# A hybrid decoder layer on eight cores: weight casts started earlier and spread, products signalled by half, the last row block in halves, and a new order on every engine

### What does this kernel compute?

```python
def reference(x, c, ...):
    c_act = jax.nn.silu(c)
    mod = c_act @ w_ada[l] + b_ada[l]
    sh1, sc1, gt1, sh2, sc2, gt2 = ...
    h = rmsnorm(x, norm_mix_g[l]) * (1.0 + sc1) + sh1
    x_rnn, y_rnn, u_pool, g_a, g_b = split(h @ w_in[l])
    xr = causal_conv(x_rnn, conv_w[l], conv_b[l])          # width 4
    hr = rg_lru(xr, ...)          # h_t = a_t h_(t-1) + sqrt(1 - a_t^2) (i_t x_t)
    branch_a = (jax.nn.gelu(y_rnn) * hr) @ w_branch_a[l]
    pooled = multiscale_pool(u_pool, w_pool[l], b_pool[l], pool_scale[l])
    branch_b = pooled @ w_branch_b[l]
    merged = sigmoid(g_a) * branch_a + sigmoid(g_b) * branch_b
    x = x + gt1 * (merged @ w_out[l])
    h = rmsnorm(x, norm_mlp_g[l]) * (1.0 + sc2) + sh2
    ff = jnp.square(jax.nn.relu(h @ w_up[l]))
    x = x + gt2 * (ff @ w_down[l])
    return rmsnorm(x, final_g)
```

### What was edited?

- The signal of GpSimd's product (weigh) is given after each of its two halves of 128 channels, and each scan waits for its own half; the counts of the other wait are doubled.
- The casts of the MLP weights start behind the fifth pair's product (weigh(4)) instead of the ninth's, and are put mostly in twos between the products up to weigh(30).
- The square of the last row block is taken in two halves, the first while the last matmuls run. The product with the final gain goes to another buffer and no longer waits for the norm; a third operation on VectorE then multiplies by the reciprocal root.
- All the written-out lists (TensorE, ScalarE, VectorE, GpSimd, SyncE) are laid out anew. Matmuls, evictions and loads are the same in number and shape. Among other things each gate_b(m, c) is now followed by branch_b(m, c), the windows of a pool tile stand together, and store_mb and load_late come in another order. The last part of the TensorE list has mix_out and transpose2 placed anew.

The diff is cut; the lists of the other engines are changed in the same manner.

```diff
@@ -443,101 +443,108 @@
             project_x(1, 0)
             project_x(1, 1)
             gates(0, 0)
+            gates(0, 1)
             project_x(2, 0)
-            gates(0, 1)
             project_x(2, 1)
             gates(1, 0)
             project_x(3, 0)
+            gates(1, 1)
             project_x(3, 1)
-            gates(1, 1)
-            transpose(1, 0)
-            transpose(1, 1)
             gates(2, 0)
-            transpose(1, 2)
-            transpose(1, 3)
             gates(2, 1)
+            for k in range(0, 4):
+                transpose(1, k)
+            gates(3, 0)
             for k in range(4, 8):
                 transpose(1, k)
-            gates(3, 0)
             project_x(4, 0)
             project_x(4, 1)
+            merge_u(0)
+            merge_u(1)
+            project_x(5, 0)
+            merge_u(2)
+            project_x(5, 1)
             transpose(2, 0)
             transpose(2, 1)
-            project_x(5, 0)
-            transpose(2, 2)
-            transpose(2, 3)
-            project_x(5, 1)
-            for k in range(4, 8):
+            gates(3, 1)
+            for k in range(2, 8):
                 transpose(2, k)
-            for k in range(0, 4):
+            for k in range(3, 6):
                 merge_u(k)
-            gates(3, 1)
-            for k in range(4, 11):
+            project_x(6, 0)
+            merge_u(6)
+            merge_u(7)
+            gates(4, 0)
...
@@ -603,101 +605,97 @@
             u_half(2, 2, 1)
             u_half(2, 3, 0)
             u_half(2, 3, 1)
-            project_x(14, 0)
-            project_x(14, 1)
-            branch_b(1, 5)
-            gate_b(1, 7)
-            gates(12, 1)
-            branch_b(1, 6)
-            transpose(8, 0)
-            gates(13, 0)
-            transpose(8, 1)
-            project_x(15, 0)
-            transpose(8, 2)
-            project_x(15, 1)
-            for k in range(3, 7):
-                transpose(8, k)
-            gates(13, 1)
-            transpose(8, 7)
-            gate_b(2, 0)
-            u_half(3, 0, 0)
-            u_half(3, 0, 1)
             branch_b(1, 7)
             for k in range(0, 3):
                 pool_win(2, k)
-            gates(14, 0)
-            project_x(16, 0)
+            project_x(14, 0)
             for k in range(3, 7):
                 pool_win(2, k)
...
@@ -985,7 +976,7 @@
             def squares(n):
                 e.wait_ge(s["a_e"], 2 * n + 2)
                 if n >= 2:
-                    e.wait_ge(s["g_mu"], n - 1)
+                    e.wait_ge(s["g_mu"], 2 * (n - 1))
                 i = 2 * (n % 2)
                 e.activation(out=a2[:, i:i + 2, :], in_=thr[n % 3][:], func=AF.Square).then_inc(s["a_s"], 1)
 
@@ -1065,6 +1056,19 @@
                 e.wait_ge(s["a_relu"], 32 * m + n + 1)
                 e.activation(out=ff[(32 * m + n) % NRING][:], in_=ps[b][:, :], func=AF.Square).then_inc(s["a_ff"], 1)
 
+            def square_half():
+
+                e.wait_ge(s["d_x2"], 31)
+                e.wait_ge(s["a_sq"], 64)
+                e.activation(out=junk2[:, 0:512], in_=x1r[3][1][:, 0:512], func=AF.Square, accum_out=stat[:, 36:37]).then_inc(s["a_sh"], 1)
+
+            def square_last():
+                e.wait_ge(s["d_x2"], 32)
+                e.activation(out=junk2[:, 512:D], in_=x1r[3][1][:, 512:D], func=AF.Square, accum_out=stat[:, 27:28]).then_inc(s["a_sq"], 1)
+                e.wait_ge(s["a_sq"], 65)
+                e.wait_ge(s["d_rc"], 4)
+                e.activation(out=stat[:, 31:32], in_=stat[:, 27:28], func=AF.Sqrt, scale=1.0 / D, bias=stat[:, 37:38]).then_inc(s["a_rt"], 1)
+
             def square_x2(m, i):
                 e.wait_ge(s["d_x2"], 8 * m + 2 * i + 2)
                 if 4 * m + i > 0:
...
@@ -1793,8 +1791,10 @@
             square_ff(3, 30)
             relu(3, 31)
             square_ff(3, 31)
-            for k in range(0, 4):
+            for k in range(0, 3):
                 square_x2(3, k)
+            square_half()
+            square_last()
 
 
         def vector(v):
...
@@ -1858,8 +1858,8 @@
                 v.scalar_tensor_tensor(out=thi[n % 3][:], in0=thi[n % 3][:], scalar=1.0, in1=xr[n % 2][:], op0=ALU.add, op1=ALU.mult).then_inc(s["d_ti"], 1)
 
             def scan(n, j):
+                v.wait_ge(s["g_mu"], 2 * n + j + 1)
                 if j == 0:
-                    v.wait_ge(s["g_mu"], n + 1)
                     if n >= 4:
                         v.wait_ge(s["g_hst"], n - 3)
                     if 16 <= n:
@@ -1966,6 +1966,20 @@
                     v.wait_ge(q_xt[i % 2], (15, 14)[i % 2] * 16 + 16 * (2 * m + i // 2 + 1))
                 v.wait_ge(s["d_o1"], 32 + q + 1)
                 v.tensor_tensor(out=x1r[m][i % 2][:, hs], in0=ps[b][:, :], in1=x1r[m][i % 2][:, hs], op=ALU.add).then_inc(s["d_x2"], 1)
+
+            def half_mean():
+                v.wait_ge(s["a_sh"], 1)
+                v.tensor_scalar(out=stat[:, 37:38], in0=stat[:, 36:37], scalar1=1.0 / D, scalar2=EPS, op0=ALU.mult, op1=ALU.add).then_inc(s["d_rc"], 1)
+
+            def norm_last():
+
+                v.wait_ge(s["d_x2"], 32)
+                v.wait_ge(q_yo[2], 48)
+                v.tensor_tensor(out=x1r[2][0][:], in0=x1r[3][1][:], in1=fgb[:], op=ALU.mult).then_inc(s["d_rc"], 1)
+                v.wait_ge(s["a_rt"], 4)
+                v.reciprocal(out=stat[:, 35:36], in_=stat[:, 31:32]).then_inc(s["d_rc"], 1)
+                v.wait_ge(s["d_rc"], 6)
+                v.tensor_scalar(out=x1r[2][0][:], in0=x1r[2][0][:], scalar1=stat[:, 35:36], scalar2=None, op0=ALU.mult).then_inc(s["d_y"], 1)
 
             def norm_out(m, i):
                 q = 4 * m + i
...
@@ -2587,8 +2594,9 @@
             residual2(3, 2, 1)
             norm_out(3, 2)
             residual2(3, 3, 0)
+            half_mean()
             residual2(3, 3, 1)
-            norm_out(3, 3)
+            norm_last()
 
 
         def gpsimd(g):
@@ -2635,7 +2643,7 @@
                 for j in range(2):
                     for lo in (0, 256):
                         ins = g.tensor_tensor(out=thi[n % 3][:, j, lo:lo + 256], in0=thi[n % 3][:, j, lo:lo + 256], in1=a2[:, i + j, lo:lo + 256], op=ALU.mult)
-                ins.then_inc(s["g_mu"], 1)
+                    ins.then_inc(s["g_mu"], 1)
 
             def keep_state(n):
                 c0 = 2 * (n % 4)
@@ -2740,80 +2748,88 @@
             load_bb(1)
             rstd_x(1, 2, 2)
             boundary(1)
-            rstd_x(2, 0, 1)
             weigh(0)
             weigh(1)
+            rstd_x(2, 0, 1)
             keep_state(0)
+            keep_state(1)
             rstd_x(3, 0, 2)
-            keep_state(1)
             weigh(2)
             weigh(3)
-            rstd_x(3, 2, 2)
             keep_state(2)
             keep_state(3)
+            rstd_x(3, 2, 2)
             rstd_x(4, 0, 2)
             boundary(2)
             weigh(4)
-            rstd_x(4, 2, 2)
+            for k in range(0, 4):
+                cast(k)
             weigh(5)
             keep_state(4)
+            rstd_x(4, 2, 2)
+            cast(4)
+            cast(5)
             keep_state(5)
             rstd_x(5, 0, 2)
             weigh(6)
+            cast(6)
+            cast(7)
             weigh(7)
             rstd_x(5, 2, 2)
+            cast(8)
+            cast(9)
             keep_state(6)
             keep_state(7)
             rstd_x(6, 0, 2)
             rstd_x(6, 2, 2)
             rstd_x(7, 0, 2)
             weigh(8)
-            for k in range(0, 4):
+            boundary(3)
+            cast(10)
+            cast(11)
+            weigh(9)
+            keep_state(8)
+            rstd_x(7, 2, 2)
+            for k in range(12, 16):
                 cast(k)
-            boundary(3)
-            keep_state(8)
-            weigh(9)
-            cast(4)
-            cast(5)
-            rstd_x(7, 2, 2)
...
@@ -2821,48 +2837,58 @@
             load_wa(0)
             load_wa(1)
             weigh(18)
-            for k in range(30, 34):
-                cast(k)
+            cast(34)
+            cast(35)
             weigh(19)
-            cast(34)
+            cast(36)
+            cast(37)
             keep_state(18)
-            cast(35)
             keep_state(19)
             weigh(20)
+            for k in range(38, 42):
+                cast(k)
             weigh(21)
-            for k in range(36, 42):
-                cast(k)
             boundary(6)
             keep_state(20)
+            cast(42)
+            cast(43)
             keep_state(21)
             weigh(22)
+            cast(44)
+            cast(45)
             weigh(23)
-            for k in range(42, 48):
-                cast(k)
+            cast(46)
+            cast(47)
             keep_state(22)
             keep_state(23)
...
@@ -2999,7 +3025,7 @@
             def store_y(m, i):
                 e.wait_ge(s["d_y"], 4 * m + i + 1)
                 row = m * TT + i * P
```

(238 more changed lines are left out.)

1138 lines of the change are left out of this document (533 added, 605 removed).

### What does the profiler show before the change?

How to read it: one execution, slowest core, us unless ns; L and a number is a source line. 1 busy time by engine, 2 the same in 40 slices (tenths; PEclk the granted TensorE clock), 3 DMA queues, 4 the chain that set the end, 5 groups by cost and what they waited for, 6 DMA issues and landing times.

```text
span 1161.3 us, 16568 instructions; the slowest of 8 cores (1147.3 to 1161.3 us)
## 1 busy us (share of the span) xinstructions
PE 1064.3 (92%) x5256; PEld 493.2 (42%) x5256; DVE 603.4 (52%) x916; ACT 635.7 (55%) x948; POOL 245.2 (21%) x387
## 2 busy tenths in 40 slices
PE   0468889999998997999999999999999999999997
PEld 0234344544543443444444444444444444444443
DVE  4587866587958867689777785003101200230022
ACT  3278896787867467866674335730462066007610
POOL 1224243044414455414333011000000000000000
PEclk9988999999999998999999999999999999999999
DMA  8999433179999899977966989612001100210111
GB/s 277 227 192 195 131 116 130 56 107 223 227 180 167 136 189 164 160 136 28 137 97 167 299 240 314 226 37 73 36 1 55 73 19 1 73 55 19 37 47 62
DMA packets 62740, 148.30 MB, mean 128 GB/s; under 512 B 6848, under 2 KB 22592, under 8 KB 61120
## 3 DMA queue, kind: packets, MB, share of 16 engines
q1 hardware_dynamic: 38336, 111.79, 31.7%
q0 software_dynamic: 24320, 35.46, 26.4%
HBM read 157.52 MB, written 41.95 MB: 172 GB/s over the span
## 4 chain that ended last, share of the span: by engine, by line
PE 71%; DMA 8%; issue 6%; POOL 5%; ACT 5%; DVE 3%; SPq 1%; DVEq 0%; ACTq 0%; POOLq 0%
PE ps L226 51%; PE ps L414 19%; POOL thi L2637 3%; DMA ada<-w_adaT 2%; DMA hM<-q_h 2%; DMA xt<-xin 2%; DMA q_mb<-mB 1%; DMA w_x<-w_in 1%; DVE xr L1835 1%; DMA wTb<-w_adaT 1%; ACT a L994 1%; PE ps L237 1%; PE ps L391 1%; ACT xn L943 1%; SPq L2894 1%
## 5 line engine op out<-in xcount | busy, mean ns | idle before, releaser
L226 PE MATMUL ps<-h2T,wup 128*128 128x512 bf16 x1024 | 222.2, 379 | 0.0
L414 PE MATMUL ps<-wdn,ff 128*128 128x512 bf16 x1024 | 221.7, 379 | 0.0
L1964 DVE TENSOR_TENSOR ps<-ps,gtb 128x512 f32<-128x512 f32 x32 | 22.4, 700 | 314.7 <-PE ps L414 314.7
L414 PEld LDWEIGHTS ps<-wdn,ff 128*128 128x128 bf16 x1024 | 100.2, 98 | 120.8
L226 PEld LDWEIGHTS ps<-h2T,wup 128*128 128x128 bf16 x1024 | 100.0, 98 | 120.1
L1835 DVE SCALAR_TENSOR_TENSOR xr<-ps,vecs,xr 128x511 f32<-128x511 f32 (+2 forms) x192 | 130.9, 739 | 14.3 <-ACT xr L961 14.0
L2637 POOL TENSOR_TENSOR thi<-thi,a 128x256 f32<-128x256 f32 x128 | 113.7, 918 | 93.7 <-ACT a L994 92.5
L1072 ACT ACTIVATE junk<-x1r 128x1024 bf16<-128x1024 f32 x16 | 16.9, 1058 | 206.5 <-DVE x1r L1968 206.5
L2598 POOL TENSOR_SCALAR stat<-stat 128x1 f32<-128x1 f32 (+1 forms) x47 | 11.3, 241 | 499.9 <-ACT junk L1072 314.5
L1054 ACT ACTIVATE ps<-ps 128x512 f32<-128x512 f32 x128 | 74.5, 582 | 53.5 <-PE ps L226 53.4
L1868 DVE TENSOR_TENSOR_SCAN thi<-thr,hst,thi 128x512 f32<-128x512 f32 x64 | 84.8, 1342 | 27.2 <-POOL thi L2637 27.1
(11 more groups left out here) (142 smaller groups left out, 1441.7 us busy)
## 6 DMA issues: line engine op xcount, KB each, us to landing
wTb<-w_adaT SPq DMA_DIRECT2D x32, 512.0 KB, 10.1
xt<-xin SPq DMA_DIRECT2D x29, 512.0 KB, 6.0
ada<-w_adaT SPq DMA_DIRECT2D x16, 512.0 KB, 17.1
q_up<-w_up POOLq DMA_DIRECT2D x32, 256.0 KB, 13.0
q_dn<-w_dn POOLq DMA_DIRECT2D x32, 256.0 KB, 19.9
x1b<-xin SPq DMA_DIRECT2D x16, 512.0 KB, 8.6
wup<-q_up SPq DMA_DIRECT2D x8, 1024.0 KB, 13.7
q_x<-x1b SPq DMA_DIRECT2D x16, 512.0 KB, 9.6
```

The lines of the kernel that those rows point to most:

```text
L226: ins = pe.matmul(ps[b][:, lo:hi], lhsT=l, rhs=r_, start=(i == 0), stop=(i == len(pairs) - 1))
L414: ins = pe.matmul(ps[b][:, :], lhsT=ff[(32 * m + n) % NRING][:, i * P:(i + 1) * P], rhs=wdn[q][:, j, hs], start=(n == 0), stop=(n == 31))
L1964: v.tensor_tensor(out=ps[b][:, :], in0=ps[b][:, :], in1=gtb2[:, hs], op=ALU.mult).then_inc(s["d_o1"], 1)
```

### How fast was the old version?

| | |
|---|---|
| time, median of 3 runs (lowest to highest) | 1164.63 us (1163.62 to 1185.71) |
| the profiled execution | 1162.87 us, span of its slowest core 1161.3 us |
| spans of the eight cores | 1147.3 to 1161.3 us |
| mean granted TensorE clock by core | 0.973 to 0.989 |
| busy time on the slowest core | TensorE 1064.3 us (92%), ScalarE 635.7 (55%), VectorE 603.4 (52%), GpSimd 245.2 (21%) |
| chain that ended last, by engine | TensorE 71%, DMA 8%, issue 6%, GpSimd 5%, ScalarE 5%, VectorE 3% |

### What happened to the run time?

Run time went down by 1.1%.

The changed kernel took 1151.87 us (median of 4 runs, 1149.77 to 1152.18). The kernel before took 1164.96 us beside it. The ratio is 0.9886, with a 95% interval of 0.9857 to 0.9914. Experiments 1 to 4 share one chip and experiments 5 and 6 another, so within each group they can be compared directly; no run of the changed kernel itself is on record there.

A forecast was written before the change was run, and what follows sets the result against it. TensorE, already near full, was taken to set the end, with roughly 35 us within reach. Terms 1 + 3 + 1.5 + 2 + 1.5 + 0.6 - 1 = 8.6 us off 1164.6 gave 1156 us, between 1146 and 1167.

The forecast's parts named there:

- 1 us was to be gained between 90 and 150 us: TensorE's wait for the GpSimd product chain at 90 to 150 us: earlier signal and shorter issue queue save 1 us.
- Issue times of casts: GpSimd queue: six casts took 3.23 us with products waiting behind; casts in twos cut the longest queue by about 2 us.
- The step on the signal by half: GpSimd product to first scan: signalling each half frees that scan one half earlier, about 1.6 us per pair.
- The wait for the stored hidden tile: Wait of 4.90 us for that tile: casts brought forward unload the DMA engines from 350 us on, saving 2 us.
- The terms for 375 to 500 us: TensorE at 375 to 500 us: 3 us from shorter chain waits, 1.5 us from a higher clock with fewer gaps.
- The cost of early casts: Early casts meet weight and input loads on the DMA engines, costing 1 us.
- the strongest way to the other side: Hand-laid order meets other wait times: one or two 5 us stalls, clock drops after each, about 1172 us; no separate chance.
- the new order was to give 1.5 us: TensorE between 150 and 350 us: the new order gives perhaps 1.5 us.
- The last block in halves: End of the kernel: half a square, and the final-gain product moved beside it, save about 0.6 us.

The follow-up runs named there:

- Experiments 1 to 4: Changed kernel with casts put back: 0.998; signal put back: 0.9852; both put back: 0.9977; kernel before with only casts and signal moved: 1.0074.
- experiments 5 and 6: Changed kernel with casts 0 to 35 put back: 1166.89 us, 0.9956; with casts 36 to 63 put back: 1160.11 us, 0.9883.

### Why was the prediction right, and where its steps were off?

- **The direction and the size held.** It forecast 8.6 us off and a time of 1156 us between 1146 and 1167 us; measured were 13.1 us and 1151.87 us (ratio 0.9886, 0.9857 to 0.9914). The total is nearer than its terms, partly by luck: more was gained between 300 and 500 us than forecast, and 4.9 us were lost between 60 and 150 us, where 1 us was to be gained between 90 and 150 us. That early and late casts decide over the whole gain was not in it.

- **The main cause of the measured outcome is a pair that works only together.** The order laid out anew removes waiting between 300 and 500 us: the median core lost 17.2 us there before, 7.3 us after, and 8.1 us with the new order but the old casts. Above all TensorE no longer stands 4.4 to 4.8 us for a tanh of ScalarE. Left with the old casts, that order opens a stall of its own at about 520 us, 12.0 us between 500 and 600 us on the median core, and the kernel was no faster than before (ratio 0.998, 0.995 to 1.001). The casts, begun at about 155 us instead of 242 us, keep this stall away: 0.3 us. On one chip, the new order took 1152.87 us with the early casts and 1169.06 us with the late ones, with GpSimd's signal as in the kernel before in both. With casts and signal moved in the old order the kernel was slower than before (1.0074, 1.0032 to 1.0116).

- **How an early cast helps 300 us later.** Before the change the DMA engines were 0.30 busy from 150 to 210 us and full (1.02) from 300 to 500 us; after, 0.73 and 0.88, and only 0.56 from 480 to 510 us. Once the engines are full, what starts late stays late. With the new order and only the first 36 casts started late, casts landed 48.8 us after their issue (median, 400 to 450 us) instead of 28.6 us, and the last rows of the conditioning weights, which SyncE loads for VectorE, 18.4 us after theirs, at most 29.9 us, instead of 5.1 us, at most 7.0 us. VectorE does its work in the order of its list, so it stood 11.80 us at such a row with the next pair's convolution behind it, and TensorE stood 14.03 us. That kernel took 1166.89 us (0.9956, 0.9923 to 0.9989). The kernel before bears the same late casts because it uses these rows later: 23 us after their issue on its slowest core, against 15 us in the new order, with landings of 11.9 to 15.7 us. This last step is read from the traces and was not tried by itself. The Trainium skill, page "DMA: Bandwidth & Descriptors", section "SWDGE vs HWDGE vs iDMA", says that transfers issued by GpSimd and those issued by SyncE feed different queues inside each DMA engine, which serves them in turn; the trace agrees, since in that kernel a SyncE load issued from 492.7 us on, behind ten casts issued from 449.7 to 484.3 us, slows from 5.1 to 18.4 us but does not take the 39.2 us (median) that those casts took.

- **Issue times of casts, which the prediction counted, were the small part.** It took the six issues of 3.23 us and the products behind them as the cost of a burst. With the early casts in place and only the last 28 put back into bursts of six, the median core lost 2.9 us between 500 and 600 us instead of 0.3 us, and the ratio of 0.9883 (0.9856 to 0.991) is that of the changed kernel: the bursts cost at most a few us, and the times do not show it. An issue row says nothing of the transfer. The Trainium skill, page "Perfetto Trace Analysis", section "DMA Instruction — SWDGE (GPSIMD)", says that such a row ends when the descriptors are written, not when the data have moved; the trace agrees, with 0.52 us for the row and 48.8 us to the landing.

- **The step on the signal by half failed.** It was to free the first scan about 1.6 us earlier per pair and to give, with the shorter queue of issues, 1 us between 90 and 150 us and 3 us between 375 and 500 us. With the signal alone put back, the kernel took 1152.87 us (0.9852, 0.9804 to 0.990): no gain that the times can show. With the late casts in both, the kernels with and without the signal by half took 1168.06 and 1169.06 us on one chip. What stood between 400 and 500 us was a wait of 4.4 to 4.8 us for ScalarE's tanh, and it stayed when casts and signal were moved in the old order. Between 60 and 150 us the kernels with the new order lost 30.4 to 33.6 us, against 26.7 and 28.6 us in the two with the old one, so this stretch got worse by 4.9 us and not better by 1. Which call of the new order costs that was not tried.

- **The wait for the stored hidden tile was under-sized and given to the wrong part.** The forecast was 2 us of 4.90 us, by early casts. All of it went, and with it the matmuls at half clock behind it. (4.90 us is the slowest core's; over the eight cores the wait was 0 to 5.2 us, with a median of 2.1 us.) But it is also gone with the new order and the old casts: the load landed 12.1 us after its issue in the changed kernel, 13.2 us with the casts put back, and 19.0 us before. Either part of the change is enough for it, since it was gone too with casts and signal moved in the old order.

- **The terms for 375 to 500 us** (3 us of waits, 1.5 us of clock) were too small together: they made 4.5 us, and the median core lost 13.7 us there before and 6.2 us after, 7.5 us less. On the slowest core the granted clock rose from 0.94 to 1.00 there.

- **The cost of early casts stayed within its term, but for this order only.** It was put at 1 us. Between 150 and 300 us the changed kernel lost 4.8 us against 4.4 us with the casts put back. In the old order casts and signal moved cost 8.9 us in this stretch, with the input loads landing in 14.8 us instead of 7.3 us: this is the strongest way to the other side that the prediction named, a stall opened elsewhere, and what keeps it shut is the order that came with the casts. In the changed kernel these loads took 12.3 us too, but ScalarE waited 4.6 us for them instead of 12.0 us. Between 150 and 350 us, where the new order was to give 1.5 us, the median core's loss fell from 7.6 to 5.0 us, and to 6.8 us with the casts put back.

- **The last block in halves** was to save 0.6 us and saved 0.85 us on the median core (7.87 to 7.02 us behind the last matmul).

- **What stays open.** Which of the lists makes the early casts harmless between 150 and 300 us was not tried, nor which one removes the waits between 300 and 500 us. Whether the signal by half is worth a few us is open too: with it put back the MLP began 6.4 us later in the one trace, on another chip, and the times do not show it. No run of the changed kernel on the chips of the experiments is on record. Over the first 690 us the median core's loss fell from 102.1 to 91.5 us, which is 10.6 of the 11.0 us by which the MLP begins earlier.

### What carries over to other kernels?

Background transfers belong where the DMA engines have room, even hundreds of microseconds ahead of their use: once the engines are full, a late start is carried along as a backlog until a small load on the critical path meets it. Look at the DMA share by stretch and at the time from issue to landing, not at how long the issue takes, and compare that landing with the time that the order leaves between a load's issue and its use. Room is not free either: in the old order the early casts met the input loads, and 8.9 us were lost there. When transfers and a hand-laid order are changed together, try each alone before crediting either: here the order (with the last block in halves) gave nothing, casts and signal alone were 0.7% slower, and all together were 1.1% faster.

### What did the runs show of the hardware that was not expected?

- A cast of 256 KB issued from 400 to 450 us landed only 37.9 to 54.2 us later when 36 earlier casts had begun late, while its issue took 0.52 us.
- A 512 KB load by SyncE took 5.1 us (median) with the DMA engines 0.56 busy, and 18.4 us, up to 29.9 us, with them 1.00 busy. The share alone does not set it: at 0.90 with the casts in twos such a load took 5.6 us, and at 0.87 with a burst of six casts some 10 us ahead of it 15.7 us.
- On VectorE the product of 1,024 float32 columns with a per-partition scalar alone took 0.75 us, against 1.23 us for the product of two tensors and 1.28 us for both in one operation. So moving the tensor product ahead left less in front of the store than one fused operation.
